# Sparse attention in pairs of heads, with its stages also in the middle of projection tiles

**Profiler page.** The page is one execution under the profiler, slowest core; times in us unless marked ns, Lnnn a source line. Parts: engine busy times, 40 slices in busy tenths (PEclk is TensorE's granted clock), DMA queues, the critical chain, the costliest instruction groups (busy, mean ns, idle before and its releaser), DMA issues.

```text
span 3629.0 us, 38196 instructions
## 1 busy us (share of the span) xinstructions
PE 3300.2 (91%) x14828; PEld 2490.7 (69%) x14828; DVE 1446.5 (40%) x3093; ACT 1013.8 (28%) x1759; POOL 282.7 (8%) x498
## 2 busy tenths in 40 slices
PE   5859988788898899999999878999999999999897
PEld 4756455567487688888878758777777776555586
DVE  3376621223233454455452340253444443332533
ACT  4212011123222533322222250333333332112321
POOL 3224201230000000000000000000000000000000
PEclk8979999889999899999999976988999899999999
DMA  6335422233333444456653322311221111222232
GB/s 149 100 100 106 110 58 64 70 80 95 104 123 102 139 144 145 128 171 185 189 189 108 107 72 47 87 36 41 56 56 53 41 47 47 64 58 64 93 99 104
DMA packets 439310, 347.51 MB, mean 96 GB/s; under 512 B 71840, under 2 KB 389473, under 8 KB 434913
## 3 DMA queue, kind: packets, MB, share of 16 engines
q1 hardware_dynamic: 406688, 242.12, 23.8%
q0 software_dynamic: 32448, 103.00, 9.6%
HBM read 321.99 MB, written 22.02 MB: 95 GB/s over the span
## 4 chain that ended last, share of the span: by engine, by line
PE 86%; DVE 6%; ACT 4%; issue 2%; DMA 1%; DVEq 0%; POOL 0%; SPq 0%; ACTq 0%; POOLq 0%
PE bank L2959 49%; PE bank L2990 14%; PE bank L2969 5%; PE bank L1971 3%; PE bank L1940 2%; PE bank L1953 1%; PE bank L2034 1%; PE bank L1906 1%; PE bank L1995 1%; PE bank L1968 1%; PE bank L1909 1%; ACT work L3021 1%; ACT X L3034 1%; PE bank L590 1%; PE bank L533 1%
## 5 line engine op out<-in xcount | busy, mean ns | idle before, releaser
L3088 DVE TENSOR_TENSOR ring_parts<-ring,ring_hi 128x1024 fp32r<-128x1024 f32 (+1 forms) x344 | 411.8, 1215 | 810.9 <-ACT ring_hi L3044 803.8
L3044 ACT ACTIVATE ring_hi<-ring 128x1024 fp32r<-128x1024 f32 (+1 forms) x344 | 355.7, 1054 | 687.9 <-DMA ring<-in_w_in 382.8
L2959 PE MATMUL bank<-A_parts,ring_hi 128*128 128x512 f32 x1072 | 449.1, 419 | 23.1 <-DVE ring_parts L3088 13.6
L2959 PE MATMUL bank<-B_parts,ring_hi 128*128 128x512 f32 (+1 forms) x1112 | 449.7, 404 | 4.5 <-DVE X_parts L3076 4.5
L2959 PE MATMUL bank<-A,ring 128*128 128x512 f32 x960 | 431.9, 608 | 0.0
L2959 PE MATMUL bank<-X_parts,ring_hi 128*128 128x512 f32 x1040 | 407.1, 391 | 0.0
L2959 PE MATMUL bank<-A_parts,ring_parts 128*128 128x512 f32 (+1 forms) x944 | 381.1, 404 | 0.0
L2959 PEld LDWEIGHTS bank<-A,ring 128*128 128x128 f32 x960 | 187.2, 197 | 228.5 <-issue 227.6
L2990 PE MATMUL bank<-ring_hi,A_parts 128*128 128x512 f32 x768 | 301.0, 392 | 8.9 <-DVE B_parts L3095 8.9
L2959 PE MATMUL bank<-B_parts,ring_parts 128*128 128x512 f32 (+1 forms) x784 | 306.0, 390 | 0.0
L2990 PE MATMUL bank<-ring_hi,B_parts 128*128 128x512 f32 x768 | 300.9, 392 | 1.8 <-DVE A_parts L3095 1.8
(11 more groups left out here) (469 smaller groups left out, 4383.2 us busy)
## 6 DMA issues: line engine op xcount, KB each, us to landing
ring<-in_w_in SPq DMA_DIRECT2D x288, 512.0 KB, 3.8
ring<-in_w_out SPq DMA_DIRECT2D x96, 512.0 KB, 3.7
work<-in_w_ada POOLq DMA_DIRECT2D x96, 512.0 KB, 4.8
ring<-in_w_in SPq DMA_DIRECT2D x48, 256.0 KB, 3.7
ring<-in_w_mem_kv SPq DMA_DIRECT2D x16, 512.0 KB, 3.8
x_keep<-X POOLq DMA_DIRECT2D x8, 1024.0 KB, 4.8
X<-x_keep POOLq DMA_DIRECT2D x8, 1024.0 KB, 8.6
X<-in_x SPq DMA_DIRECT2D x4, 1024.0 KB, 14.8
```

The lines of the kernel that those rows point to most:

```text
L2959: mm = nc.tensor.matmul(K.ps(st)[0:w, 0:t["n"]], lhsT=wp[:, j, :], rhs=columns(ap, kk), start=first, stop=end)
L3044: nc.scalar.activation(slot_view[key](ring_hi), slot_view[key](ring), ACT.Copy).then_inc(s_hi, 1)
L3088: nc.vector.tensor_tensor(slot_view[key](ring_lo), slot_view[key](ring), slot_view[key](ring_hi), ALU.subtract).then_inc(s_lo, 1)
```

**Timings so far.**

- time, median of three runs: 3635.52 us (3633.15 to 3639.91)
- span of the profiled execution: 3629.0 us
- TensorE busy: 3300.2 us, 91%
- VectorE busy: 1446.5 us, 40%
- ScalarE busy: 1013.8 us, 28%
- chain that ended last, TensorE's share: 86%
- of it projection tiles (L2959): 49%
- of it value sums (L1971), scores (L1940), transposes (L1953): 3%, 2%, 1%
- of it compression (L1906, L1909): 1%, 1%

**Task.**

```python
def compress(a, pos, w1, w2):                     # 31 blocks of 32 tokens, stride 16
    blk = a[:, cidx] + pos[None, None, :, None, :]
    blk = blk.transpose(0, 1, 3, 2, 4).reshape(B, n_cmp, G, CMP_LEN * dh)
    return jax.nn.gelu(blk @ w1) @ w2
...
def block(args):                                  # one block of 128 queries
    s_c = jnp.einsum('bqghd,bjgd->bqghj', qb, k_cmp)
    s_c = s_c - slopes * (tf[:, None] - cmp_mid[None, :])
    p_c = masked_softmax(s_c, mask_c, -1)
    o_c = jnp.einsum('bqghj,bjgd->bqghd', p_c, v_cmp)
    ...
    s_s = s_s - slopes * dist_s
    p_s = masked_softmax(s_s, mask_s, (-2, -1))
    o_s = jnp.einsum('bgqhnl,bgqnld->bgqhd', p_s, v_sel)
    ...
    s_w = s_w - slopes * dw
    p_w = masked_softmax(s_w, mask_w, -1)
    o_w = jnp.einsum('bqghk,bkgd->bqghd', p_w, v_win)
    return gb[..., 0:1] * o_c + gb[..., 1:2] * o_s + gb[..., 2:3] * o_w
...
y_n = o * jax.nn.silu(zn)
```

**Modification.**

- The unit becomes a pair of heads with one query block: 32 pairs, one after each of 32 projection tiles. Its four scores, ordered so that partitions 0 to 63 and 64 to 127 alternate, use banks 2 to 5, and so do its transposes. Tiles in that stretch alternate between banks 0 and 1.
- Scores, scaling of the weights (new, `nsa_w`) and value sums are placed after the first half of a tile's matmuls; transposes stand after the tile.
- Softmax sum and gate are multiplied into the exponentials ahead of the transposes. The value sum has the values as weights (128x64) and the transposed exponentials as moving data (128 columns), so it comes out transposed, and all three branches are summed in one bank; the 32 closing transposes and the adding on VectorE fall away.
- The compressed branch is computed once for four pairs (`nsa_cs`, `nsa_cw`, `nsa_ct`).
- The slope of a head is divided out of the query (a table `c_qscale`) and comes back as the factor of the reduction, so the slope tables and the negation of each maximum fall away.
- `cmp` alternates between keys and values, and the position term rides along as a fifth group of columns instead of 64 one-column products.
- Three of the six full-precision tiles that were spread between the stages of the next mixer's first head move into the stretch of the pairs.

```diff
 PROJ_BANKS = (0, 1, 2)
+PAIR_BANKS = (0, 1)
 SIDE_BANKS = (3, 4, 5, 6, 7)
...
+    def middle(n):
+
+        out = [("nsa_s", n)] if n < len(pairs) else []
+        if n % TT == 0 and n < len(pairs):
+            out.append(("nsa_cw", n // TT))
+        if 0 <= n - 1 < len(pairs):
+            out.append(("nsa_w", n - 1))
+        if 0 <= n - 2 < len(pairs):
             out.append(("nsa_v", n - 2))
-            if units[n - 2][2:] == (TT - 1, 1):
-                out.append(("nsa_o", n - 2))
+            if pairs[n - 2][2] == TT - 1:
+                out.append(("nsa_o", (n - 2) // TT))
         return out
 
+    def ending(n):
+
+        out = [("nsa_t", n - 1)] if 0 <= n - 1 < len(pairs) else []
+        if n % TT == 0 and n < len(pairs):
+            out.append(("nsa_ct", n // TT))
+        if n % TT == TT - 1 and n + 1 < len(pairs):
+            out.append(("nsa_cs", (n + 1) // TT))
+        return out
+
     script += G[0]
-
-    between = [G[1] + M[0][0:2], NZ[2:4] + G[2] + M[0][2:5], NZ[4:6] + G[3] + M[0][5:8] + M[1][0:2], NZ[6:8] + M[1][2:8]]
-    per_group = len(units) // N_G
+    script.append(("nsa_cs", 0))
+    MV = lambda h, j: [M[h][2 + 3 * j], M[h][3 + 3 * j], M[h][4 + 3 * j]]
+    phase = [G[1][0:3] + [G[1][3], G[1][4], NZ[2]] + M[0][0:2] + [NZ[3]],
+             G[2] + [NZ[4]] + MV(0, 0) + [NZ[5]],
+             G[3] + [NZ[6]] + MV(0, 1) + [NZ[7]],
+             M[1][0:2] + MV(1, 0) + MV(1, 1) + [("h_whole", 0)] + MZ[0:3]]
     n = 0
-    for g, tiles in enumerate(between):
-        for i, t in enumerate(tiles):
-            script.append(t)
-            while n < per_group * g + per_group * (i + 1) // len(tiles):
-                script += attention_steps(n)
-                n += 1
-    script.append(("h_whole", 0))
-    script += attention_steps(n) + attention_steps(n + 1)
+    for st in [s_ for part in phase for s_ in part]:
+        if st[0] == "tile":
+            K.mids[paired(st)] = middle(n)
+            script += [st] + ending(n)
+            n += 1
+        else:
+            script.append(st)
+    while n < len(pairs) + 2:
+        script += middle(n) + ending(n)
+        n += 1
 
...
+    for n in range(len(pairs)):
+        for kind in ("nsa_s", "nsa_t"):
+            K.uses[kind, n] = [(i, 2 + i, 1) for i in range(4)]
+    for n in range(len(pairs) // TT):
+        K.uses["nsa_cs", n] = [(0, 7, 1)]
+        K.uses["nsa_ct", n] = [(0, 7, 1)]
+        K.uses["nsa_o", n] = [(0, 6, 1)]
...
+        n = (N_G + 1) * N_CMP
         for b in range(2):
             bk.take(pe, st, b)
+        pe.wait_ge(s_pos, 1)
         w1 = [K.slot_ap(st, s_).rearrange("p (l h) -> p l h", h=C_HID) for s_ in range(4)]
-        for s_ in range(4):
-            pe.wait_ge(*K.slot_loaded(st, s_))
-        for b in range(2):
-            r = slice(64 * b, 64 * b + 64)
-            for l in range(C_LEN):
+        for l in range(C_LEN):
+            if l % 8 == 0:
+                pe.wait_ge(*K.slot_loaded(st, l // 8))
+            for b in range(2):
+                r = slice(64 * b, 64 * b + 64)
                 rhs = kvc[r, :, l:l + C_STEP * (N_CMP - 1) + 1:C_STEP]
-                nc.tensor.matmul(ps(st, b)[:, 0:n].rearrange("p (g j) -> p g j", j=N_CMP), lhsT=w1[l // 8][r, l % 8, :], rhs=rhs, start=(l == 0),
-                                 stop=(l == C_LEN - 1))
-            for l in range(C_LEN):
-                mm = nc.tensor.matmul(ps(st, b)[:, n:n + 1], lhsT=w1[l // 8][r, l % 8, :], rhs=pos[r, l:l + 1],
-                                      start=(l == 0), stop=(l == C_LEN - 1))
-            mm.then_inc(bk.full_sem(st, b), 1)
+                mm = nc.tensor.matmul(ps(st, b)[:, 0:n].rearrange("p (g j) -> p g j", j=N_CMP), lhsT=w1[l // 8][r, l % 8, :], rhs=rhs, start=(l == 0),
+                                      stop=(l == C_LEN - 1))
+                if l == C_LEN - 1:
+                    mm.then_inc(bk.full_sem(st, b), 1)
 
...
     def pe_nsa_s(pe, st):
-        g, j, qb, hh = units[st[1]]
-        r = slice(64 * hh, 64 * hh + 64)
+        g, j, qb = pairs[st[1]]
         nk = (qb + 1) * P
-        if (j, qb, hh) == (0, 0, 0):
+        if (j, qb) == (0, 0):
             pe.wait_ge(s_swap[g % 2], 32 * (g // 2 + 1))
             pe.wait_ge(*bk.released(("tile", 3, "ksw", g)))
-            pe.wait_ge(*bk.released(("tile", 3, "nq", 2 * g)))
-            pe.wait_ge(*bk.released(("tile", 3, "nq", 2 * g + 1)))
-            if g == 0:
-                pe.wait_ge(*bk.released(("cmp2", 0), "k"))
-        lhsT = qT[g % 2][j][r, qb * P:(qb + 1) * P]
-        keys = (kcmp[r, g * N_CMP:(g + 1) * N_CMP], (ksw, kws)[hh][r, g % 2, 0:nk], (kws, ksw)[hh][r, g % 2, 0:nk])
-        for b, rhs in enumerate(keys):
-            bk.take(pe, st, b)
-            nc.tensor.matmul(ps(st, b)[:, 0:rhs.shape[1]], lhsT=lhsT, rhs=rhs, start=True,
-                             stop=True).then_inc(bk.full_sem(st, b), 1)
+        if qb == 0:
+            pe.wait_ge(*bk.released(("tile", 3, "nq", 2 * g + j)))
+        for i in range(4):
+            b, hh = i // 2, i % 2
+            r = slice(64 * hh, 64 * hh + 64)
+            keys = (ksw, kws)[(b + hh) % 2]
+            bk.take(pe, st, i)
+            nc.tensor.matmul(ps(st, i)[:, 0:nk], lhsT=qT[g % 2][j][r, qb * P:(qb + 1) * P], rhs=keys[r, g % 2, 0:nk], start=True,
+                             stop=True).then_inc(bk.full_sem(st, i), 1)
+
+    def pe_nsa_cs(pe, st):
+        g, j = st[1] // 2, st[1] % 2
+        pe.wait_ge(*bk.released(("cmp2", 0), "k"))
+        pe.wait_ge(*bk.released(("tile", 3, "nq", st[1])))
+        bk.take(pe, st)
+        for qb in range(TT):
+            mm = nc.tensor.matmul(ps(st)[:, qb * 64:(qb + 1) * 64], lhsT=qT[g % 2][j][:, qb * P:(qb + 1) * P],
+                                  rhs=kz[:, g, :, :].rearrange("p h c -> p (h c)"), start=True, stop=True)
+        mm.then_inc(bk.full_sem(st), 1)
+
+    def pe_nsa_ct(pe, st):
+        pe.wait_ge(s_cw, st[1] + 1)
+        bk.take(pe, st)
+        for hh in range(2):
+            mm = nc.tensor.transpose(ps(st)[:, hh * P:(hh + 1) * P], ec[:, hh, :, :].rearrange("p t c -> p (t c)"), K.ident[:, :])
+        mm.then_inc(bk.full_sem(st), 1)
 
     def pe_nsa_t(pe, st):
-        u = st[1]
-        g, j, qb, hh = units[u]
-        for b in range(3):
-            pe.wait_ge(s_exp, 3 * u + b + 1)
-            bk.take(pe, st, b)
-            if b == 0:
-                mm = nc.tensor.transpose(ps(st, b)[0:N_CMP, 0:P], ec[:, u % 2, :], K.ident[:, :])
-            else:
-                for kt in range(qb + 1):
-                    mm = nc.tensor.transpose(ps(st, b)[:, kt * P:(kt + 1) * P], esb[u % 2][b - 1][:, kt * P:(kt + 1) * P],
-                                             K.ident[:, :])
-            mm.then_inc(bk.full_sem(st, b), 1)
+        n = st[1]
+        qb = pairs[n][2]
+        for i in range(4):
+            pe.wait_ge(s_w, 4 * n + i + 1)
+            bk.take(pe, st, i)
+            for kt in range(qb + 1):
+                mm = nc.tensor.transpose(ps(st, i)[:, kt * P:(kt + 1) * P], es[:, n % 2, i, kt * P:(kt + 1) * P], K.ident[:, :])
+            mm.then_inc(bk.full_sem(st, i), 1)
 
     def pe_nsa_v(pe, st):
-        u = st[1]
-        g, j, qb, hh = units[u]
-        if u == 0:
+        n = st[1]
+        g, j, qb = pairs[n]
+        gj = n // TT
+        if n == 0:
             pe.wait_ge(*bk.released(("cmp2", 0), "v"))
-        if (j, qb, hh) == (0, 0, 0):
+        if (j, qb) == (0, 0):
             pe.wait_ge(*bk.released(("turn", "vv", g)))
-        for b in range(3):
-            pe.wait_ge(*bk.released(("nsa_t", u), b))
-        bk.take(pe, st)
-        o = ps(st)
-        nc.tensor.matmul(o[:, 0:N_HD], lhsT=cT[0:N_CMP, u % 2, :], rhs=vcmp[0:N_CMP, g, :], start=True, stop=True)
-        for b in (1, 2):
+        if qb == 0:
+            pe.wait_ge(*bk.released(("nsa_ct", gj)))
+            bk.take(pe, ("nsa_o", gj))
+        for i in range(4):
+            pe.wait_ge(*bk.released(("nsa_t", n), i))
+        o = ps(("nsa_o", gj))
+        rows = slice(32 * qb, 32 * qb + N_CMP)
+        for hh in range(2):
+            nc.tensor.matmul(o[64 * hh:64 * hh + 64, qb * P:(qb + 1) * P], lhsT=vcmp[rows, g, :], rhs=cT[rows, gj % 2, hh, :],
+                             start=True, stop=False)
+        for b in range(2):
             for kt in range(qb + 1):
-                mm = nc.tensor.matmul(o[:, b * N_HD:(b + 1) * N_HD], lhsT=pTb[u % 2][b - 1][:, kt * P:(kt + 1) * P],
-                                      rhs=vv[:, g % 2, kt, (b - 1) * N_HD:b * N_HD], start=(kt == 0), stop=(kt == qb))
-        mm.then_inc(bk.full_sem(st), 1)
-
-    def pe_nsa_o(pe, st):
-        u = st[1]
-        pe.wait_ge(s_comb, u + 1)
-        bk.take(pe, st)
-        par = (u // 8) % 2
-        for tt in range(TT):
-            mm = nc.tensor.transpose(ps(st)[:, tt * P:(tt + 1) * P], obuf[:, par, tt, :], K.ident[:, :])
-        mm.then_inc(bk.full_sem(st), 1)
+                for hh in range(2):
```

(236 more changed lines are left out.)

79 lines of the change are left out of this document (19 added, 60 removed).

**Predicted.** TensorE was taken to bound the stretch, busy for 679.39 of 709 us, so its work, waits and clock count. Gains less a 5 us loss summed to 122 us, giving 3512 us, range 3450 to 3575.

**Outcome.** The kernel now needs 7.0% less time.

The kernel after the change takes 3380.77 us (median of four runs, 3379.65 to 3384.99) against 3634.64 us before: a ratio of 0.9303, with a 95% interval from 0.929 to 0.9317. That is 254 us less, where 122 us were forecast.

The account below looks back on a forecast made before the run.

Parts of the forecast that it names:

- the overlap of two heads' products: Scores and value sums on alternating halves of TensorE: up to half of some 150 us might go; 40 us counted.
- the clock: Attention stretch: denser, shorter attention bursts should return some of TensorE's granted clock, 25 us of the 80 us lost to it.
- the swap of the value sums' operands: Value sums: half the weights but twice the columns, so alone no gain; 0.129 us an instruction before and after.
- The waits: TensorE's 30 us of waits in the stretch: mid-tile stages give softmax and copies a whole tile, about 25 us gained.
- The compression: Compression: the one-column products, two runs of about 13.6 us, go, gaining 27 us.
- The strongest way to slower: TensorE waits mid-tile for VectorE's reductions or copies, 8 us for each of 32 pairs, ending near 3770 us; slower: chance 0.05.
- Three tiles fewer beside the next mixer's first head: Next mixer's first head: three tiles fewer to cover it, a loss of 5 us.
- fewer products of the compressed branch and the dropped closing transposes: Attention stretch: batching the compressed branch and dropping the closing transposes gains about 10 us.

**Why the prediction was wrong: right in kind, too small by half.**

**The direction and the place were right.** TensorE bounds the stretch of the attention before and after, and the gain came from its work, its waits and its clock, as the prediction had it. Its terms added up to 122 us, and 254 were measured. Two of them were mis-sized: the overlap of two heads' products, counted at 40 us and measured at 109, and the clock, counted at 25 us and worth up to 79.

**The main cause: products of two heads run at once in the two halves of TensorE's array.** The prediction saw that scores (queries times keys) and value sums (softmax weights times values) would alternate between halves, reckoned that up to half of some 150 us might go, and counted about half of that, 40 us, because no row showed it. It is worth 109 us: with the halves kept apart, and every product as after the change, the kernel took 3489.71 us against 3380.77, at the same granted clock of 0.99. By trace, scores went from 43.2 to 84.1 us of busy time (41), value sums from 42.2 to 84.0 (42), those of the compressed branch from 13.9 to 27.3 (13), and the compression from 39.7 to 56.4 us (17). The prediction did not name the last two, and the factor was a full two in scores and sums. That the swap of the value sums' operands gains nothing by itself was right: 12 instructions took 1.55 us before, and 1.53 us with the halves apart:

```profile
2593.60 1.53 PE L2018 MATMUL bank<-work 128*64 128x128 f32 x12
```

The Trainium skill has this as a rule, in "TensorE: Matmul & The Clock Gate", "Part 3: Packing small matmuls — row/col tiling": small products at different positions of the array run concurrently. The trace agrees, with 84.0 against 42.2 us for the value sums. The Trainium skill's page "TensorEngine Tiling (Array Packing)", "When to Use Tiling", names the very step taken here for products with 64 columns: swap the moving and the stationary operand, then use column tiles. The same page of the Trainium skill, "Theoretical Speedup", gives "Up to 2×" for dimensions of 64; by that, half of the sums' time would have been the estimate. It came to half.

**The clock was counted at 25 us and gave back up to 79.** The granted clock of the stretch from the compressed values to the end of the next mixer's first head rose from 0.90 over 854.1 us to 0.99 over 643.1 us. What a share below 1 costs there is at most its part of the length: 0.10 x 854.1 = 85 us before and 0.01 x 643.1 = 6 after. (The engine also waited in part of that time, so 79 us is an upper bound, as far as the two digits of the shares carry: some 7 us either way.) One run allows a test of this working. The old kernel with half of its units moved into the middle of tiles has 0.96 over 786.5 us, that is 31 us, so the clock should give back 54 us there; the stretch became 67.6 us shorter, 11.6 of them waits, which leaves 56.

Before the change the clock fell within bursts of attention, in some even where TensorE hardly waited. In this burst of the kernel before, which starts at 2353.97 us, it waits once, for 0.17 us (by stretch: from:to, length, PE busy, granted clock, DMA share, GB/s):

```profile
2354.00:2358.00 4.00, 4.00 (x23) 1.00 0.47 131
2358.00:2362.00 4.00, 3.71 (x15) 0.66 0.00 0
2362.00:2366.00 4.00, 4.00 (x11) 0.50 0.02 4
2366.00:2370.00 4.00, 4.00 (x18) 0.98 0.01 1
```

The engine is busy, the clock drops to half (1.2 in place of 2.4 GHz) behind scores, transposes and value sums, and it comes back during the next projection tile. So a busy engine lost its clock here. More often a wait came with the fall, as in this burst, where the transposes had waited 2.42 us for VectorE:

```profile
2437.37 0.41 PE L1953 MATMUL bank<-ident,work 128*128 128x128 f32 x2 [2.42 <-DVE work L2322]
```
```profile
2434.00:2437.80 3.80, 1.36 (x8) 1.00 0.52 140
2437.80:2451.50 13.70, 13.61 (x39) 0.50 0.01 2
```

Two things of the change each hold the clock. With the halves kept apart but the stages in mid-tile, 0.99; with overlapping halves but all stages after the tile, 0.98; with neither, 0.93; and the old kernel with half of its units moved into the middle of tiles, and nothing else, rose from 0.90 to 0.96 and took 3564.15 us, 70 us less. So in these runs the clock fell most where attention was both long at a stretch and thin, one half of the array at a time. Such bursts also hold waits, and every run that shortened them had fewer of these too (with half of the old units moved, 20.6 in place of 32.2 us). What the waits alone do to the clock in the attention was not separated and stays open.

**The waits: right.** Counted at 25 us, because softmax and copies would have a whole tile to finish; they fell from 32.2 to 11.1 us, 21 us.

**The compression: right in size for what was counted.** It was to lose 27 us by the one-column products, and lost 19 (75.4 to 56.4 us) with its two halves in turn, and 17 more by their overlap. The fifth group of columns, which took their place, makes each product longer, and the 27 left that out: 64 products took 13.99 us before, and 128 of the wider ones take 33.1 us with the halves in turn.

**The strongest way to slower did not come.** TensorE was to wait in mid-tile, 8 us for each pair. With the stages where the change put them two waits among 32 pairs are left, of 1.1 and 0.7 us, and one of 4.6 us of a projection tile for its operand. Such waits come when nothing stands between: with all stages of a pair after the tile TensorE waits 56.6 us and the kernel takes 3438.1 us, 57 more. Of these waits 42.8 us are transposes, and what they waited for last was not a bank but VectorE's scaling of the weights, which stands behind its reductions of the new scores. Half a tile of matmuls between scores and transposes is what hides it.

**Three tiles fewer beside the next mixer's first head** were to cost 5 us. One wait of 4.7 us now stands in that head, and everything after it changed by 1.9 us.

Put together: overlap 109, clock and waits together up to 100, compression's fewer products 19. The rest of the 254 is some 26 us, of which 8 lie between the medians and the two profiled executions. What is left is an estimate of what fewer products of the compressed branch and the dropped closing transposes are worth, counted at 10 us; it is a remainder, not a measurement, and larger if the clock's share is below its bound.

**What to carry to other kernels.**

Where a product fills only half of the array's rows or columns, give it a partner for the other half and count a factor of two, as scores and value sums showed here, not a fraction of it; swapping the moving and the stationary operand can make such pairs. Read the granted clock beside the busy share: where a busy engine stood at 0.5 here, a burst of thin products, often with a wait in it, had come before, and pairing the products (0.98 with all stages after the tile) or cutting the bursts into short ones between full-array work (0.99 with the halves apart) kept the clock. When a stage needs what another engine makes only behind the products just issued, put half a tile of other work between: that was worth 57 us.

**What the runs showed of the hardware that was not expected.**

- TensorE runs products of the other half of the rows ahead of the program's order. With the scores ordered head by head, two instructions, 0.48 us each, still ended together in 0.49 us, and the total of all scores stayed at 43 us; only other work between the heads separated them, at 84 us.
- The pace of the compression's products does not follow the clock. Their moving data is read with a stride of 16 elements. With the halves in turn, 128 instructions took 33.1 us, that is 0.26 us each, and they went as fast in the first 3 us at a clock of 1.00 as behind them at 0.50; with the halves together a pair took 0.27 us at 1.00. What the overlap gave there, 16 us, is overlap and not clock. The same 3.1 us at either clock, the instructions of the compression alone, with the halves in turn (from:to, length, PE busy, granted clock, DMA share, GB/s):

```profile
2202.10:2205.20 3.10, 3.10 (x13) 1.00 0.63 159
2206.00:2209.10 3.10, 3.10 (x13) 0.50 0.00 0
```

A longer stretch with the halves in turn, and then one after the change:

```profile
2210.00:2230.00 20.00, 20.00 (x81) 0.50 0.00 1
```
```profile
2203.00:2220.00 17.00, 16.97 (x128) 1.00 0.12 32
```

- In these last two rows the clock stays down through 20 us of busy products of one half, and stays up through 17 us of the same products in both halves.
